# Latent keys made transposed, two heads at a time, with their rotated part turned once

**Profiler page.** One profiled execution on the slowest core, in us unless ns is written; L12 is line 12 of the kernel. 1 busy time (PEld: TensorE's weight loads), 2 busy tenths in 40 slices (PEclk: granted clock), 3 DMA queues, 4 the chain that ended last, 5 costly groups with the idle time before them and its releaser, 6 DMA issues.

```text
span 1002.5 us, 12704 instructions
## 1 busy us (share of the span) xinstructions
PE 871.5 (87%) x4421; PEld 435.2 (43%) x4421; DVE 423.2 (42%) x1082; ACT 245.4 (24%) x560; POOL 138.1 (14%) x373
## 2 busy tenths in 40 slices
PE   4699999999989989999879999999999977666860
PEld 2355546644445555446633444444444433332320
DVE  3586888544388646035721323222221321211226
ACT  5411023103267664114010111111111211111102
POOL 1401002020000000001010222122121321221210
PEclk9799999999999999999789999999999988989995
DMA  9952204366700320034859999999999999999946
GB/s 341 348 169 49 84 0 120 101 199 245 269 2 1 105 106 1 20 148 168 336 212 390 377 418 418 419 421 420 420 421 421 418 418 418 418 418 419 419 189 251
DMA packets 52613, 263.58 MB, mean 263 GB/s; under 512 B 11171, under 2 KB 13531, under 8 KB 25696
## 3 DMA queue, kind: packets, MB, share of 16 engines
q1 hardware_dynamic: 40320, 246.04, 60.9%
q0 software_dynamic: 12080, 17.00, 6.1%
q10 hardware_dynamic: 176, 0.05, 0.0%
HBM read 265.66 MB, written 22.01 MB: 287 GB/s over the span
## 4 chain that ended last, share of the span: by engine, by line
PE 43%; issue 38%; POOL 6%; DVE 5%; DMA 4%; ACT 2%; POOLq 1%; SPq 0%; DVEq 0%; ACTq 0%
PE PS L729 14%; PE PS L992 6%; PE PS L918 4%; DMA BIG<-in_w_mod 3%; POOL held L578 2%; PE PS L925 2%; PE PS L639 2%; PE PS L694 2%; PE PS L955 2%; POOL BIG L587 2%; PE PS L1078 1%; PE PS L964 1%; DMA BIG<-xh_d,gidx 1%; DVE sml L1941 1%; PE PS L802 1%
## 5 line engine op out<-in xcount | busy, mean ns | idle before, releaser
L729 PE MATMUL PS<-BIG 128*128 128x512 f32 (+2 forms) x352 | 139.8, 553 | 0.0
L729 PEld LDWEIGHTS PS<-BIG 128*128 128x128 f32 x352 | 64.2, 190 | 68.6 <-issue 68.3
L1178 PE MATMUL PS<-BIG,GM 128*64 128x512 f32 x336 | 79.0, 613 | 7.2 <-DMA BIG<-in_moe_w 6.0
L1159 PE MATMUL PS<-S5Z,QKV 128*128 128x512 f32 x192 | 83.4, 592 | 0.0
L1156 PE MATMUL PS<-BIG,QKV 128*64 128x512 f32 x288 | 64.2, 596 | 7.2 <-DMA BIG<-in_moe_w 5.5
L578 POOL TENSOR_TENSOR held<-held 1x1 f32<-1x1 f32 x147 | 27.1, 185 | 310.3 <-PE PS L1132 169.7
L2300 DVE TENSOR_TENSOR QKV<-PS,QKV 64x512 f32<-64x512 f32 x50 | 34.4, 688 | 81.3 <-PE PS L1178 51.9
L1481 ACT ACTIVATE QKV<-PS,fcp 128x128 f32<-128x128 f32 x128 | 48.3, 458 | 63.1 <-PE PS L1132 63.1
L1149 PE MATMUL PS<-BIG,QKV 128*32 128x256 f32 x768 | 47.8, 400 | 12.8 <-DMA BIG<-in_moe_w 12.8
L2280 DVE TENSOR_SCALAR QKV<-PS,fcp 128x128 f32<-128x128 f32 x128 | 43.7, 405 | 33.2 <-PE PS L1132 33.2
L992 PE MATMUL PS<-BIG 128*128 128x512 f32 x128 | 56.1, 595 | 0.0
(11 more groups left out here) (480 smaller groups left out, 1158.2 us busy)
## 6 DMA issues: line engine op xcount, KB each, us to landing
BIG<-in_moe_w SPq DMA_DIRECT2D x84, 1024.0 KB, 21.2
BIG<-in_moe_w SPq DMA_DIRECT2D x21, 2048.0 KB, 22.9
S5Z<-in_moe_w SPq DMA_DIRECT2D x40, 1024.0 KB, 18.7
BIG<-in_w_mod SPq DMA_DIRECT2D x12, 2048.0 KB, 7.9
S5Z<-in_moe_w SPq DMA_DIRECT2D x10, 2048.0 KB, 22.8
BIG<-in_w_in SPq DMA_DIRECT2D x3, 2048.0 KB, 17.4
QKV<-in_x SPq DMA_DIRECT2D x8, 512.0 KB, 11.3
BIG<-in_w_out SPq DMA_DIRECT2D x2, 2048.0 KB, 11.8
```

Of the source, the lines that this page charges most:

```text
L729: ins = mm(dst[:, c0:width], hT[:, k, tok], wslot(n, width)[:, k, c0:width], start=(k == 0), stop=(k == KD - 1))
L1159: ins = mm(bank(2 + m), hgT[:, k, :], w13(side)[:, m, k, :], start=(k == 0), stop=(k == KD - 1))
L1178: ins = mm(PS[64 * n:64 * n + 64, 2560:3072], hidT[:, k % 2, 64 * (k // 2):64 * (k // 2) + 64], w2s(side)[:, k, 512 * n:512 * (n + 1)], st ...
```

**Old kernel.**

| what | value |
|---|---|
| time, median of 3 runs | 1003.13 us (1002.63 to 1018.23) |
| the profiled execution's own time | 1004.4 us |
| its span | 1002.5 us |
| PE (TensorE) busy | 871.5 us, 87% |
| DVE (VectorE) busy | 423.2 us, 42% |
| ACT (ScalarE) busy | 245.4 us, 24% |
| POOL (GpSimd) busy | 138.1 us, 14% |
| first product of a ukv tile | 259.5 us from the span's start |
| first scores | 274.85 us from the span's start |

**Task.**

```python
kv = (rms_norm(ckv, kv_norm_g) @ w_ukv).reshape(b, length, MLA_HEADS, MLA_NOPE + MLA_V)
k_nope, v = kv[..., :MLA_NOPE], kv[..., MLA_NOPE:]
if use_rope:
    q_rope = axial_rope(q_rope, cos, sin)
    kr = axial_rope(kr, cos, sin)
k_rope = jnp.broadcast_to(kr[:, :, None, :], (b, length, MLA_HEADS, MLA_ROPE))
...
s = jnp.einsum("bqhd,bkhd->bhqk", q, k).astype(jnp.float32) * MLA_SCALE
p = jax.nn.softmax(s, axis=-1)
o = jnp.einsum("bhqk,bkhe->bqhe", p.astype(v.dtype), v)
```

**Patch.** The columns of `w_ukv` are loaded as two halves, all nope keys and all values, in two loads. The six ukv products become four key products with the weights as the stationary side (two heads, 512 or 256 tokens each), which come out transposed, and three value products of two tiles each. VectorE copies the keys straight to `MKT` and the values to `MVV`. The rope keys of all six tiles are turned once, behind the products of the S5 gate, into banks 4 and 5, and ScalarE copies them to the four heads behind its two sigmoids.

```diff
--- before.py
+++ after.py
@@ -287,9 +287,9 @@
         ztiles = [("u", h) for h in U_ORDER]
         ztiles += [("q", t) for t in range(NCT, NT)] + [("k", t) for t in range(NT)] + [("m", t) for t in range(NT)]
         ztiles += [("v", t) for t in range(5)] + [("uq", 2), ("uq", 3), ("uq", 4), ("g", 0), ("g", 1), ("v", 5), ("uq", 5)]
-        ztiles += [("ukv", t) for t in range(NT)]
+        ztiles += [("kn", i) for i in range(4)] + [("nv", i) for i in range(3)]
         zi = {w: n for n, w in enumerate(ztiles)}
-        turns = [w for w in ztiles if w[0] in ("q", "k", "m", "uq", "ukv")]
+        turns = [w for w in ztiles if w[0] in ("q", "k", "m")] + [("uq", 2), ("uq", 3), ("kr", 0), ("uq", 4), ("uq", 5)]
         ti = {w: n for n, w in enumerate(turns)}
 
         blocks = [("d", h, t) for h in range(DH) for t in range(NLT)] + [("l", h, t) for h in range(MH) for t in range(NLT)]
@@ -512,7 +512,9 @@
             small(GM[:, :], a["b_mod"][0][M_G * D:(M_G + 1) * D].partition_broadcast(P), "gm_in")
             small(wglu[:, :, :], a["s5_w_glu"][0].rearrange("(k p) n -> p k n", p=P), "small_in")
             small(wuq[:, :, :], a["mla_w_uq"][0].rearrange("(k p) n -> p k n", p=P), "small_in")
-            small(wukv[:, :], a["mla_w_ukv"][0], "small_in")
+            for part in range(2):
+                small(wukv[:, MH * MN * part:MH * MN * (part + 1)].rearrange("p (h f) -> p h f", h=MH),
+                      a["mla_w_ukv"][0].rearrange("p (h s f) -> p s h f", h=MH, s=2)[:, part], "small_in")
             small(wrt[:, :, 0:NGR], a["moe_w_group"][0].rearrange("(k p) n -> p k n", p=P), "small_in")
             small(wrt[:, :, NGR:], a["moe_w_router"][0].rearrange("(k p) n -> p k n", p=P), "small_in")
             small(brt[:, 0:NGR], a["moe_b_group"][0].partition_broadcast(P), "small_in")
@@ -701,7 +703,7 @@
                 n = ti[w]
                 pe.wait_ge(sem("qr"), n + 1)
                 if n >= 2:
-                    pe.wait_ge(sem("turned_out"), n - 1)
+                    pe.wait_ge(sem("turned_out"), n if turns[n - 1] == ("kr", 0) else n - 1)
                 b = 4 + n % 2
                 src = QR[:, n % 2, :]
                 if w[0] in ("q", "k"):
@@ -716,6 +718,29 @@
                         ins = tr(PS[0:MQ, 512 * b + h * P:512 * b + (h + 1) * P], src[:, h * MQ:(h + 1) * MQ], ident)
                 ins.then_inc(sem("turned"), 1)
 
+            def turn_rope():
+
+                n = ti[("kr", 0)]
+                pe.wait_ge(sem("qr"), n + 1)
+                pe.wait_ge(sem("turned_out"), n)
+                for t in range(NT):
+                    ins = tr(PS[0:MR, 2048 + t * P:2048 + (t + 1) * P], KR[:, t, :], ident)
+                ins.then_inc(sem("turned"), 1)
+
+            def project_latent(kind, i):
+                dst = z_bank((kind, i))
+                pe.wait_ge(sem("turned_out"), ti[("m", NT - 1)] + 1)
+                if kind == "kn":
+                    pr, half = divmod(i, 2)
+                    t0, nt = (0, 512) if half == 0 else (512, TOK - 512)
+                    ins = mm(dst[:, 0:nt], wukv[:, P * pr:P * pr + P], CKVT[:, t0:t0 + nt], start=True, stop=True)
+                else:
+                    for j in range(2):
+                        t = 2 * i + j
+                        ins = mm(dst[:, MH * MV * j:MH * MV * (j + 1)], CKVT[:, t * P:(t + 1) * P], wukv[:, MH * MN:],
+                                 start=True, stop=True)
+                ins.then_inc(sem("z"), 1)
+
             def project(kind, t):
                 w = (kind, t)
                 dst = z_bank(w)
@@ -728,14 +753,11 @@
                     for k in range(KD):
                         ins = mm(dst[:, c0:width], hT[:, k, tok], wslot(n, width)[:, k, c0:width],
                                  start=(k == 0), stop=(k == KD - 1))
-                elif kind == "uq":
+                else:
                     pe.wait_ge(sem("turned_out"), ti[("m", t)] + 1)
                     lt = slice((t - NCT) * P, (t - NCT + 1) * P)
                     for k in range(2):
                         ins = mm(dst[:, 0:MH * MQ], CQT[:, k, lt], wuq[:, k, :], start=(k == 0), stop=(k == 1))
-                else:
-                    pe.wait_ge(sem("turned_out"), ti[("m", t)] + 1)
-                    ins = mm(dst, CKVT[:, tok], wukv[:, :], start=True, stop=True)
                 ins.then_inc(sem("z"), 1)
 
             def s5_kernel(d):
@@ -808,7 +830,7 @@
 
             def gated():
                 pe.wait_ge(sem("yg"), 1)
-                pe.wait_ge(sem("small_in"), 16 * 7)
+                pe.wait_ge(sem("small_in"), 16 * 8)
                 for mo in range(2):
                     dst = z_bank(("g", mo))
                     for k in range(2):
@@ -877,25 +899,21 @@
             mod_rows(2, 0, 7)
             turn_mod(1, 6)
             gated()
+            turn_rope()
             project("v", 5)
             mod_rows(2, 1, 7)
             turn_tile(("uq", 4))
             project("uq", 5)
-            project("ukv", 0)
+            project_latent("kn", 0)
+            project_latent("kn", 1)
             turn_tile(("uq", 5))
-            project("ukv", 1)
-            turn_tile(("ukv", 0))
             mod_rows(2, 2, 7)
-            project("ukv", 2)
-            turn_tile(("ukv", 1))
-            project("ukv", 3)
-            turn_tile(("ukv", 2))
-            project("ukv", 4)
-            turn_tile(("ukv", 3))
+            project_latent("kn", 2)
+            project_latent("kn", 3)
+            project_latent("nv", 0)
             mod_rows(2, 3, 7)
-            project("ukv", 5)
-            turn_tile(("ukv", 4))
-            turn_tile(("ukv", 5))
+            project_latent("nv", 1)
+            project_latent("nv", 2)
             turn_mod(2, 7)
             pe.wait_ge(sem("turned_out"), len(turns))
             pe.wait_ge(sem("z_free"), len(ztiles))
@@ -1301,8 +1319,10 @@
                     ins = A(KT[:, :, tok], src, ACT.Copy)
                 elif kind == "uq":
                     ins = A(MQT[0:MQ, :, lt], src[0:MQ], ACT.Copy, scale=MSCALE)
-                elif kind == "ukv":
-                    ins = A(MKT[0:MQ, :, tok], src[0:MQ], ACT.Copy)
+                elif kind == "kr":
+                    act.wait_ge(sem("y_out"), 16 * CH)
+                    for h in range(MH):
+                        ins = A(MKT[MN:MQ, h, :], PS[0:MR, 2048:2048 + TOK], ACT.Copy)
                 else:
                     if t >= NCT:
                         for j in range(2):
@@ -1376,15 +1396,10 @@
                 act.wait_ge(sem("z"), zi[("g", mo)] + 1)
                 A(yt1[:, mo].rearrange("p j c -> p (j c)"), bank(zi[("g", mo)] % 4), ACT.Sigmoid,
                   bias=cols[:, R_BGLU + mo:R_BGLU + mo + 1]).then_inc(sem("s5_sig"), 1)
+            turn_out(("kr", 0))
             turn_out(("uq", 4))
             turn_out(("uq", 5))
-            turn_out(("ukv", 0))
-            turn_out(("ukv", 1))
-            turn_out(("ukv", 2))
-            turn_out(("ukv", 3))
             mod_copy(2, 7)
-            turn_out(("ukv", 4))
-            turn_out(("ukv", 5))
 
 
             def probs(u):
@@ -1863,12 +1878,13 @@
                     d3 = dst[:, 0:MH * MQ].rearrange("p (h f) -> p h f", h=MH)
                     st(cp(d3[:, :, 0:MN], s3[:, :, 0:MN]))
                     rope(d3[:, :, MN:], s3[:, :, MN:], MH, MR // 2, lt, 32)
+                elif kind == "kn":
+                    pr, half = divmod(t, 2)
+                    t0, nt = (0, 512) if half == 0 else (512, TOK - 512)
+                    for g in range(2):
+                        st(cp(MKT[0:MN, 2 * pr + g, t0:t0 + nt], src[MN * g:MN * (g + 1), 0:nt]))
                 else:
-                    s3 = src.rearrange("p (h f) -> p h f", h=MH)
-                    d3 = dst[:, 0:MH * MQ].rearrange("p (h f) -> p h f", h=MH)
-                    st(cp(d3[:, :, 0:MN], s3[:, :, 0:MN]))
-                    st(cp(d3[:, :, MN:], bc(KR[:, t, :], MH, 1)))
-                    st(cp(MVV[:, t, :].rearrange("p (h f) -> p h f", h=MH), s3[:, :, MN:]))
+                    st(cp(MVV[:, 2 * t:2 * t + 2, :].rearrange("p t e -> p (t e)"), src))
                 st.settle()
                 if n is not None:
                     cp(sml[:, 506:507], epsb[:, :]).then_inc(sem("qr"), 1)
@@ -1914,6 +1930,7 @@
             tt(YG, yt1, YT, ALU.mult).then_inc(sem("yg"), 1)
             evacuate(("uq", 2))
             evacuate(("uq", 3))
+            cp(sml[:, 511:512], epsb[:, :]).then_inc(sem("qr"), 1)
             evacuate(("uq", 4))
             mod_cols(1, (6, 2), 6, "modc")
             dve.wait_ge(sem("yg"), 1)
@@ -1924,12 +1941,10 @@
                 cp(sml[:, 509 + mo:510 + mo], epsb[:, :]).then_inc(sem("z_free"), 1)
             evacuate(("v", 5))
             evacuate(("uq", 5))
-            evacuate(("ukv", 0))
-            evacuate(("ukv", 1))
-            evacuate(("ukv", 2))
-            evacuate(("ukv", 3))
-            evacuate(("ukv", 4))
-            evacuate(("ukv", 5))
```

(6 more changed lines are left out.)

**After the run.** The kernel needs nearly the same time, 0.28% less.

| what | before | after |
|---|---|---|
| time, median of 22 runs each | 1001.99 us | 998.93 us (994.71 to 1001.21) |
| ratio to before | 1 | 0.9972, 95% interval 0.9961 to 0.9984 |
| span of the profiled execution | 1002.5 us | 996.3 us |
| first product of the S5 gate to the first scores | 29.20 us | 26.15 us |

The kernel is faster by 0.28%, about 2.8 us (1.6 to 3.9), within 2%. The changed kernel was timed once more among the experiments.

What follows compares the result with a forecast made beforehand. TensorE was taken to bound the stretch up to the first scores: 3.5 us less after the last query turn, about 0.66 us added by narrow transposes, net 2.9 us, giving 1000.2 us, range 998.4 to 1002.4.

Steps and rivals of the forecast that it cites:

- The mechanism: Between the last query tile and the first scores, TensorE bounds; removing 24 latent-tile transposes and the tail gives net 2.9 us.
- From the last query turn to the scores: Products, modulation pieces, restarts and last eviction with hand-over on TensorE's path: 9.3 us after the change, 3.5 less than 12.8.
- Six narrow turns behind the gate: Six narrow transposes added on TensorE behind the gate's products, costing about 0.66 us.
- ScalarE's copies hidden: ScalarE's four copies of 768 columns, 0.9 us each, fit in its idle time before the next query tile.
- The last modulation piece in time: Its load starts 0.66 us later, takes 7.6 us, lands near 266.1; TensorE comes near 266.8, almost no gain lost.
- The way to slower: Up-weight load in about 900 more packets, some 4.6 us, could delay the first projection's weights: 1004.8 us; slower's chance 0.01.
- All of it reaches the end: Behind the stretch nothing is a fixed time: attention, routing and experts should all start earlier by the 2.9 us gain.

**Why the prediction was right.**

The prediction said 1000.2 us (998.4 to 1002.4), 2.9 us less than before, nearly all of it from TensorE's time between the last query tile and the first scores. Measured were 998.93 us, against 1001.99 for the kernel before timed beside it, and a ratio of 0.9972 (0.9961 to 0.9984). The mechanism was right, and its stretch came out as forecast. That the whole time agrees so closely is in part luck: one stage behind the stretch differed by 4 us between two executions of the changed kernel.

**The main cause.** TensorE bounds the stretch from the S5 gate to the first scores, and the change takes 24 transposes of latent tiles out of it, for 6 narrow ones. That stretch fell from 29.20 to 26.15 us, by 3.05 us. With 24 transposes put back and nothing else changed it was 28.76 us (all in one place) or 28.42 us (spread out), so they cost TensorE 2.61 or 2.27 us; less the 0.66 us of the 6 narrow ones, 1.95 or 1.61 us of the 3.05 remain as their gain. Most of the rest is waiting: TensorE was idle in the stretch for 1.93 us before and 1.11 us after. The last tile's hand-over (its product's eviction by VectorE, its turn and its copy ahead of the scores) is a small part: taking its wait out of the kernel before by another order, with all transposes kept, gave 0.56 us.

**From the last query turn to the scores: 9.3 us forecast, 12.8 before.** It took 9.13 us (260.68 to 269.81). The terms were nearly right: one and a half key products 1.49 us against 1.3 and three value products 2.78 us (0.86 and 1.92) against 2.6, both with the restarts for which the forecast had 0.4 apart, two modulation pieces 1.85 us each as forecast, and the last product's end to the scores 1.15 us (268.66 to 269.81) against 1.3. Four products of 256 columns took 0.86 us, as two of 512 had before. VectorE's copies stayed in TensorE's shadow up to the last one, though a key product needs two copies of 64 x 512 at 686 ns each where a value product needs one of 128 x 512 at 692 ns.

**Six narrow turns behind the gate: 0.66 us forecast.** They took 0.66 us on the chain. In the Trainium skill, the page "TensorE: Matmul & The Clock Gate", section "Part 4: PE-mode transpose", puts one transpose of 128 x 128 in bf16 at about 275 ns in the context of a kernel. The records here, in float32, agree for one (272 to 283 ns mean). But 96 in a row took 10.48 us, 0.109 us each, since their records overlap: the chain has to be summed by what a run of them takes. An estimate from the page's figure, at 275 ns each, would have put the 18 transposes saved at two and a half times their cost.

**ScalarE's copies hidden: 0.9 us each forecast.** They were hidden. Only their size was off: the four took 2.88 us, 0.72 us each. The row that the forecast took, 897 ns, is an exponential of 128 x 768 with a sum, where these are plain copies of 32 x 768; no run shows which difference counts.

**The last modulation piece in time.** It was forecast to land 0.7 us before TensorE wants it. It took 7.5 us to land, and TensorE did not wait for it.

**The way to slower: some 900 more packets of the split up-weight, 4.6 us.** This step failed, though the forecast time did not rest on it. The software queue's packets went from 12,080 to 12,096 in the whole execution, 16 more where 900 were reckoned. All 16 are under 512 bytes (11,171 such packets in the kernel before, 11,187 in the changed kernel profiled again), and the number of larger ones stayed the same. The two loads occupied GpSimd for 1.50 us instead of 0.58, in a stretch where it waits 26.7 us afterwards. A packet is thus not a piece of 256 bytes. The Trainium skill, page "DMA: Bandwidth & Descriptors", section "Queues, rings and completion order", says that a packet is typically some 9 to 17 descriptors. The count here agrees in that pieces share a packet; how many do, no run here shows.

**All of it reaches the end.** This was forecast as a plain shift, and it is supported but not shown to the microsecond. From the first scores to the long run of the output projection it took 148.27 us before and 148.21 us after, but 147.19 us in the changed kernel profiled again, so that stage too has two lengths that do not go with the kernel. With 96 transposes added the time rose to a ratio of 1.0069 (1.0044 to 1.0095), as a full shift of 10.5 us would make it. But with 48 it was 0.9999 (0.9984 to 1.0015) where a full shift means 1.0024, and with 24 it was 0.9974 (0.9954 to 0.9994) in one place and 0.9978 (0.9958 to 0.9998) spread out, where it means about 1.000; the ratios alone show no cost of 24 transposes.

The granted clock accounts for much of that. Every run has its mean granted clock on record, and within one kernel the runs with a lower one took longer. Lines fitted afterwards to all runs of the experiments and of the changed kernel (a level for each kernel, one slope for all, 0.29 us longer for each 0.001 less clock; the one run of 1167.55 us left out) compare the kernels at the same clock. By this estimate the changed kernel is longer by 2.6 us (1.5 to 3.8) with 24 transposes in one place, 1.8 us (0.7 to 2.8) with 24 spread out, 4.3 us (3.2 to 5.4) with 48 and 9.3 us (7.8 to 10.9) with 96, where the stretch grew by 2.61, 2.27, 5.23 and 10.47 us. So no stage behind it need take up a delay. The kernel before is longer than the changed kernel by 3.8 us (3.1 to 4.5), where the stretch says 3.05. The runs with 24 in one place and with 48 had a higher mean clock (0.954 and 0.952) than the first runs of the changed kernel (0.948); by the fit that is why their ratios lay low. Whether the added transposes raise the clock or the batches of runs differ by chance stays open.

**What to carry to other kernels.**

Where a product is made only to be turned, make it the other way round: with weights as the stationary side the same columns cost the same here (6.3 us of products before, 3.0 + 3.0 after), and the transposes, their evictions and a hand-over between two engines go. A part that all heads share is turned once and copied by an engine that is idle. Where an effect is 3 us in 1000, read it from the stretch of the trace that holds it, from one fixed instruction to another: the stretch repeated to 0.01 us, while the time of single runs moved by more than the effect.

**What the runs showed of the hardware that was not expected.**

- The granted clock falls at different points in different executions of the same kernel: it was 0.73 to 0.75 in the routing stage of one and 0.82 to 1.00 in that of the other. The first expert product came 238.67 us behind the first scores in the one and 234.42 us in the other.
- VectorE's copy of 64 x 512 from PSUM took 686 ns and that of 128 x 512 took 692 ns: with half the partitions it is no quicker.
- Splitting one load of 2 KB rows into two loads of 256-byte pieces added 16 packets, all under 512 bytes, and 0.9 us of GpSimd's time, and the landing time stayed at 11.6 us.
